# Layer 0 experts: 192 tokens through the dense tables, 64 by gathered rows, and modulation rows on column tiles

### What does this kernel compute?

```python
def peer_ffn(h, w_q, sub_keys, u_tab, v_tab):        # u_tab, v_tab: 16384 x 1024 float32
    q = (xb @ w_q).reshape(T, 8, 2, 128)
    s = einsum('thpd,hpnd->thpn', q, sub_keys)
    s1, i1 = top_k(s[:, :, 0], 16);  s2, i2 = top_k(s[:, :, 1], 16)
    top_s, pos = top_k(all 256 sums of a head, 16)    # 8 heads x 16 = 128 rows for each token
    idx = i1[...] * 128 + i2[...]
    g = softmax(top_s)
    act = gelu(einsum('thkd,td->thk', u_tab[idx], xb))
    return einsum('thk,thkd->td', g * act, v_tab[idx])
# per layer: ms = split(silu(c) @ w_mod[l] + b_mod[l], 6)
```

### What was edited?

- 192 tokens stay dense. U product: per block of 128 weights one matmul over 384 columns (high and low tokens side by side) and one over 192, where it was three over 256; VectorE adds the two halves (`hs`) before gelu. V product: ten matmuls of 512 columns for twelve.
- 24 groups are built per 16 steps for 32, so one or two groups per step, and `ohA` is kept for all 24 groups and made once. `wd` is laid out with the tokens of one step side by side.
- The other 64 tokens need 64 x 128 rows of each table. GpSimd gathers them in 64 sets of 128 rows per table, one set per step, U and V in turn. VectorE takes the dot products in even steps and, in odd steps, adds the scaled V rows to a sum `s_out`; ScalarE does gelu, weight and scaling. After the loop two pairs of matmuls join the side results.
- The table stream uses four half slots of the ring (four steps ahead, six before); the third slot holds two U and two V sets.
- Modulation rows: eight matmuls of 32 weight columns on four column tiles, with 4 partial rows added by the column step; the last jobs of layer 0's mixer (`mod0c`) run right after `mod0b`, and VectorE no longer takes two of the first four jobs.

```diff
+DENSE = 192
+SPARSE = T - DENSE
+SIDE = DENSE - P
+assert SPARSE == SIDE == P // 2
+PICKS = SIDES // 2 * TOPK
+ROWSETS = SPARSE * PICKS // P
+NG = DENSE // BUILD
+HALF = SLOT // 2
...
+def step_groups(n):
+
+    if n >= P - SLICE:
+        return []
+    return list(range(NG + NG * n // SLICE, NG + NG * (n + 1) // SLICE))
...
-        wd = sb("wd", [P, 2, T, SLICE])
+        wd = sb("wd", [P, 2, SLICE, DENSE])
...
+        def half_slot(n):
+            return ring[:, n % 4 // 2, HALF * (n % 2):HALF * (n % 2 + 1)]
+        def table(n):
+            return half_slot(n)[:, 0:D], half_slot(n)[:, D:2 * D]
+        def table_landed(eng, n):
+            eng.wait_ge(s("uv_landed%d" % (n % 4)), 16 * (n // 4 + 1))
...
+                if j == UV_END:
+                    for n in range(P):
+                        if n < 4:
+                            sp.wait_ge(s("slot_used"), TURN[UV_BEFORE[n // 2]] + 1)
+                        else:
+                            sp.wait_ge(s("u_lo"), n - 3)
+                            sp.wait_ge(s("v_lo"), n - 3)
+                        sp.dma_start(half_slot(n), io["uv"][n]).then_inc(s("uv_landed%d" % (n % 4)), 16)
...
+            def gather_u(q):
+                if q >= 2:
+                    pool.wait_ge(s("s_dotted"), q - 1)
+                pool.indirect_dma_start(s_u[q % 2], None, io["u_rows0"],
+                                        bass.IndirectOffsetOnAxis(ap=s_row[:, q:q + 1], axis=0)
+                                        ).then_inc(s("s_u_landed%d" % (q % 2)), 16)
+
+            def gather_v(q):
+                if q >= 2:
+                    pool.wait_ge(s("s_added"), q - 1)
+                pool.indirect_dma_start(s_v[q % 2], None, io["v_rows0"],
+                                        bass.IndirectOffsetOnAxis(ap=s_row[:, q:q + 1], axis=0)
+                                        ).then_inc(s("s_v_landed%d" % (q % 2)), 16)
+            nc.gpsimd.memset(s_out, 0.0).then_inc(s("s_cleared"), 1)
+            pool.wait_ge(s("slot_used"), TURN[UV_BEFORE[RING - 1]] + 1)
+            pool.wait_ge(s("s_rows"), 1)
+            for q in range(2):
+                gather_u(q)
+                gather_v(q)
             for n in range(P):
                 pool.wait_ge(s("v_hi"), n + 1)
-                nc.gpsimd.tensor_tensor(vs[:, n % 2, 1, :], table(JOB[("uv", 0)], n)[1],
-                                        vs[:, n % 2, 0, :].bitcast(F32), ALU.subtract).then_inc(s("v_lo"), 1)
+                nc.gpsimd.tensor_tensor(vs[:, n % 2, 1, :], table(n)[1], vs[:, n % 2, 0, :].bitcast(F32),
+                                        ALU.subtract).then_inc(s("v_lo"), 1)
+                q = n // 2
+                if n % 2 == 0 and q + 2 < ROWSETS:
+                    gather_u(q + 2)
+                if n % 2 == 1 and q + 2 < ROWSETS:
+                    gather_v(q + 2)
...
-                for k in range(KD):
-                    ins = mm(b[0:1, :], condT[:, k:k + 1], w[:, k, :], start=k == 0, stop=k == KD - 1)
-                    if k == 0 and job in ASIDE and n > 0:
-                        ins.then_inc(s("aside_used"), 1)
-                    if k == 0 and job not in ASIDE and stage != "mod0":
-                        hand_back(ins)
+                for half in range(2):
+                    for j in range(4):
+                        k = 4 * half + j
+                        ins = mm(b[32 * j:32 * j + 32, :], condB[:, k, :], w[:, k, :], start=half == 0, stop=half == 1)
+                        if k == 0 and job not in ASIDE and job > 0 and job != UV_END:
+                            hand_back(ins)
                 full(ins, g)
...
             adaln_jobs("mod0b")
+            adaln_jobs("mod0c")
...
+            b = bank_free(pe, "spread0", 0)
+            full(mm(b[:, 0:3 * PICKS].rearrange("p (n c) -> p n c", n=3), twice[P - SPARSE:P, :],
+                    picking[0].pick[P - SPARSE:P, :, :], start=True, stop=True), 0)
+            for h in range(2):
+                b = bank_free(pe, "spread0", 4 + 2 * h)
+                for k in range(4):
+                    for e in range(2):
+                        ins = mm(b[SPARSE * e:SPARSE * (e + 1), k * P:(k + 1) * P], hT[:, 4 * h + k, DENSE:T], ident[:],
+                                 start=True, stop=True)
+                full(ins, 4 + 2 * h)
...
+            def u_product(n, groups):
+
+                h = psum[:, HBANK[n % 2], 0:2 * DENSE].rearrange("p (c t) -> p c t", c=2)
+                for k in range(KD):
+                    u_hi, u_lo = (us[:, n % 2, a, k * P:(k + 1) * P] for a in range(2))
+                    mm(h, u_hi, xs[:, :, k, 0:DENSE], start=k == 0, stop=False, skip_group_check=True)
+                    ins = mm(h[:, 0], u_lo, xs[:, 0, k, 0:DENSE], start=False, stop=k == KD - 1, skip_group_check=True)
+                    if k == KD // 2 - 1 and groups:
+                        group(groups[0])
+                ins.then_inc(s("h_ready"), 1)
+
+            def v_whole_tile(n):
+                g_hi, g_lo = gs[:, n % 2, 0:P], gs[:, n % 2, DENSE + SIDE:2 * DENSE]
                 for h in range(2):
-                    ins = products(psum[:, 2 * t + h, :], [gs[:, n % 2, a, t * P:(t + 1) * P] for a in range(2)],
-                                   [vs[:, n % 2, b, 512 * h:512 * h + 512] for b in range(2)],
-                                   start, stop, used and h == 0)
-                    if stop:
-                        full(ins, 2 * t + h)
+                    v_hi, v_lo = (vs[:, n % 2, a, 512 * h:512 * h + 512] for a in range(2))
+                    out = psum[:, h, :]
+                    mm(out, g_hi, v_hi, start=n == 0, stop=False, skip_group_check=True)
+                    mm(out, g_hi, v_lo, start=False, stop=False, skip_group_check=True)
+                    ins = mm(out, g_lo, v_hi, start=False, stop=n == P - 1, skip_group_check=True)
+                    if n == P - 1:
+                        full(ins, h)
+
+            def v_side_tile(n):
+                for h in range(2):
+                    v_hi, v_lo = (vs[:, n % 2, a, 512 * h:512 * h + 512] for a in range(2))
+                    mm(psum[:, 2 + h, :], gs[:, n % 2, P:DENSE + SIDE], v_hi, start=n == 0, stop=n == P - 1,
+                       skip_group_check=True)
+                    ins = mm(psum[0:SIDE, 2 + h, :], gs[:, n % 2, P:DENSE], v_lo, start=False, stop=n == P - 1,
+                             skip_group_check=True)
+                    if n == P - 1:
+                        full(ins, 2 + h)
                 return ins
...
+                groups = step_groups(n)
                 pe.wait_ge(s("u_lo"), n + 1)
-                at_least(pe, "gelu_done", n - 1)
-                for k in range(KD):
-                    ins = products(psum[:, HBANK[n % 2], 0:T], [us[:, n % 2, a, k * P:(k + 1) * P] for a in range(2)],
-                                   [xs[:, b, k, :] for b in range(2)], k == 0, k == KD - 1)
-                    if k == KD // 2 - 1 and build:
-                        group(g)
-                ins.then_inc(s("h_ready"), 1)
+                at_least(pe, "h_summed", n - 1)
+                u_product(n, groups)
                 if n > 0:
                     v_waits(n - 1)
-                for t in range(TILES):
-                    used = t == 1 and n % 2 == 1 and n < P - 1
-                    if used:
-                        pe.wait_ge(s("v_lo"), n + 1)
-                    if n > 0:
-                        ins = v_tile(n - 1, t, start=n == 1, used=used)
-                        if t == TILES - 1:
-                            ins.then_inc(s("v_done"), 1)
-                    if build and t == 0:
-                        group(g + 1)
+                    v_whole_tile(n - 1)
+                if len(groups) > 1:
+                    group(groups[1])
+                if n > 0:
+                    v_side_tile(n - 1).then_inc(s("v_done"), 1)
             v_waits(P - 1)
-            for t in range(TILES):
-                v_tile(P - 1, t, stop=True)
+            v_whole_tile(P - 1)
+            v_side_tile(P - 1)
+            pe.wait_ge(s("h_summed"), P)
+            pe.wait_ge(s("joined_ready"), 1)
+            pe.wait_ge(s("side_copied"), 1)
+            pe.wait_ge(s("s_added"), ROWSETS)
+            for h in range(2):
+                b = bank_free(pe, "join0", 4 + h)
+                mm(b, joined[:, SIDE:SIDE + P], side_out[:, 512 * h:512 * h + 512], start=True, stop=False)
+                full(mm(b, joined[:, 0:P], s_out[:, 512 * h:512 * h + 512], start=False, stop=True), 4 + h)
...
+                if g == IN_ROWS:
+                    bank_full(dve, "mod1d", column_group("mod1d", 0))
+                if g < NG:
+                    V.tensor_tensor(ohA(g), places(rep16[:], P), tokens(0, P), ALU.is_equal)
...
+            def dot(q):
+                dve.wait_ge(s("s_u_landed%d" % (q % 2)), 16 * (q // 2 + 1))
+                V.scalar_tensor_tensor(s_u[q % 2], s_u[q % 2], 1.0, s_x, ALU.mult, ALU.mult,
```

(151 more changed lines are left out.)

148 lines of the change are left out of this document (67 added, 81 removed), and 2 rows, old and new, of the table STAGES.

### Where does the old version spend its time?

One profiled execution on the slowest core, in us unless ns is written; L12 is line 12 of the kernel. 1 busy time (PEld: TensorE's weight loads), 2 busy tenths in 40 slices (PEclk: granted clock), 3 DMA queues, 4 the chain that ended last, 5 costly groups with the idle time before them and its releaser, 6 DMA issues.

```text
span 2135.4 us, 31126 instructions; the slowest of 8 cores (2119.4 to 2135.4 us)
## 1 busy us (share of the span) xinstructions
PE 1904.1 (89%) x12208; PEld 1417.2 (66%) x12208; DVE 1440.5 (67%) x3211; ACT 670.8 (31%) x1286; POOL 777.2 (36%) x347
## 2 busy tenths in 40 slices
PE   4999889999989899999999999999997987775986
PEld 1824478888674488888888888888895854422332
DVE  3852745554358899999999999999744954164433
ACT  2412522223152144344334444333444411110000
POOL 0500031222061045555555555555443501104552
PEclk8986789999799789999999999999998998786998
DMA  9541200000455424444444444444456330336994
GB/s 297 178 172 52 79 1 1 1 1 11 158 195 200 159 80 158 159 158 158 155 151 151 153 150 153 157 159 158 163 193 200 119 119 0 150 126 212 333 321 161
DMA packets 35795, 304.34 MB, mean 143 GB/s; under 512 B 5869, under 2 KB 6638, under 8 KB 20546
## 3 DMA queue, kind: packets, MB, share of 16 engines
q1 hardware_dynamic: 20018, 244.67, 32.2%
q0 software_dynamic: 15632, 57.66, 8.4%
HBM read 301.75 MB, written 0.57 MB: 142 GB/s over the span
## 4 chain that ended last, share of the span: by engine, by line
PE 51%; DVE 17%; POOL 11%; ACT 9%; DMA 7%; issue 4%; SPq 0%; DVEq 0%; ACTq 0%; POOLq 0%
PE psum L973 16%; POOL vs L519 10%; PE psum L804 7%; PE psum L583 5%; DMA ring<-in_u_rows,shared 5%; DVE shared L1757 5%; PE psum L630 3%; ACT vs L2240 3%; DMA ring<-in_stream 2%; PE psum L638 2%; ACT us L2221 2%; PE psum L1100 2%; PE psum L1171 1%; PE psum L1228 1%; ACT shared L2243 1%
## 5 line engine op out<-in xcount | busy, mean ns | idle before, releaser
L519 POOL TENSOR_TENSOR vs<-ring,vs 128x1024 fp32r<-128x1024 f32 x128 | 476.3, 3721 | 486.2 <-ACT vs L2240 486.2
L973 PE MATMUL psum<-vs,gs 128*128 128x512 f32 x1536 | 403.7, 400 | 19.2 <-POOL vs L519 19.2
L973 PE MATMUL psum<-xs,us 128*128 128x256 f32 x3072 | 415.9, 286 | 0.6 <-ACT wd L2228 0.6
L973 PEld LDWEIGHTS psum<-xs,us 128*128 128x128 f32 x3072 | 394.5, 192 | 11.1 <-issue 0.6
L973 PEld LDWEIGHTS psum<-vs,gs 128*128 128x128 f32 x1536 | 272.9, 189 | 73.7 <-POOL vs L519 27.6
L1757 DVE TENSOR_TENSOR shared<-shared,wd 128x256 f32<-128x256 f32 x128 | 224.7, 1756 | 75.8 <-ACT shared L2243 75.8
L583 PE MATMUL psum<-ring,condT 128*1 128x512 f32 x352 | 170.4, 644 | 21.4 <-DMA ring<-in_stream 21.1
L1717 DVE TENSOR_TENSOR ohA<-rep,shared 128x1024 bf16<-128x1024 bf16 x256 | 174.2, 681 | 0.0
L1735 DVE TENSOR_TENSOR us<-ring,us 128x1024 fp32r<-128x1024 f32 x128 | 155.7, 1216 | 7.5 <-ACT us L2221 7.4
L1926 DVE SCALAR_TENSOR_TENSOR arena<-ring,psum 128x1024 f32<-128x1024 f32 x52 | 63.5, 1221 | 110.5 <-DMA ring<-in_u_rows,shared 96.7
L2240 ACT ACTIVATE vs<-ring 128x1024 fp32r<-128x1024 f32 x128 | 134.3, 1049 | 3.9 <-PE psum L973 3.8
(11 more groups left out here) (453 smaller groups left out, 2753.8 us busy)
## 6 DMA issues: line engine op xcount, KB each, us to landing
ring<-in_stream SPq DMA_DIRECT2D x114, 2048.0 KB, 9.5
ring<-in_dft SPq DMA_DIRECT2D x1, 2048.0 KB, 8.2
arena<-in_filter POOLq DMA_DIRECT2D x1, 1216.0 KB, 15.8
x<-in_x SPq DMA_DIRECT2D x1, 1024.0 KB, 20.3
shared<-in_masks SPq DMA_DIRECT2D x1, 1024.0 KB
arena<-in_window POOLq DMA_DIRECT2D x1, 1024.0 KB, 24.4
ring<-in_u_rows,shared POOLq DMA_INDIRECT x52
ring<-in_v_rows,shared POOLq DMA_INDIRECT x52
```

The lines of the kernel that those rows point to most:

```text
L519: nc.gpsimd.tensor_tensor(vs[:, n % 2, 1, :], table(JOB[("uv", 0)], n)[1], vs[:, n % 2, 0, :].bitcast(F32), ALU.subtract).then_inc(s("v_lo ...
L973: ins = mm(out, a[ka], b[kb], start=start and n == 0, stop=stop and n == 2, skip_group_check=True)
```

### How long did it take before?

| per step of the expert loop (1100 to 1500 us) | engine | times per step | mean ns of one |
|---|---|---|---|
| `us` low part (L1735) | VectorE | 1 | 1215 |
| `gw` = gelu x `wd` (L1757) | VectorE | 1 | 1914 |
| `ohA` one-hots (L1717) | VectorE | 2 | 680 |
| reduce into `wd` (L1730) | VectorE | 2 | 547 |
| `ohB` (L1721) | VectorE | 4 | 247 |
| `ohE` (L1715) | VectorE | 2 | 211 |
| `gs` low part (L1762) | VectorE | 1 | 413 |
| build matmuls (L954) | TensorE | 16 | 63.7 us busy in the window |
| high parts of U and V (L2221, L2240) | ScalarE | 1 each | 1046, 1047 |

### Faster or slower?

The edit hardly moved the run time (-0.37%).

The changed kernel takes 2133.74 us (median of 20 runs, 2127.17 to 2181.13) against 2142.46 us before; the ratio is 0.9963, with a 95% interval of 0.995 to 0.9977. The gain is 8.7 us where 152 were forecast, and the time lies outside the predicted range. A second, slower state of the program is left out of the ratios.

What follows compares the result with a forecast made beforehand. The prediction took the expert loop to set the time, with TensorE and VectorE nearly full and four resources at 5.1 to 5.5 us per step after the change. Its sum was 2142 - 122 - 35 - 9 + 15 = 1991 us; range 1930 to 2075.

Steps and rivals of the forecast that it cites:

- the expert loop: Expert loop: 5.8 us for a step with builds and 5.2 for the last 16, 733 us, so 122 us less.
- VectorE's new pass over 1024 gathered elements: Expert loop, VectorE: an added pass over 1024 elements, put at 1.2 us, like `us`.
- imperfect overlap: Expert loop: four resources at 5.1 to 5.5 us, each in strict order, taken as 5.8 us for a step with builds.
- the saved one-hots: Expert loop, VectorE: `ohA` goes, 1.36 us less per step.
- the quarter less of building: Expert loop, VectorE: the builds shrink by a quarter, 0.6 us less per step.
- GpSimd's own term: Expert loop, GpSimd: needs 3.9 us plus an issue of 0.94, about 5.1 us per step.
- TensorE's saving: Expert loop, TensorE: U, V and builds fall to 2.45 + 2.65 + 0.81 for 7.53, factor 0.785, about 5.2 us per step.
- The gate product: Expert loop, VectorE: `gw` falls from 1.91 us, put down to the 64-byte stride of `wd`, to some 0.35.
- modulation rows: Outside the loop: rows of 7 to 9 us shorten on four column tiles, part then waits for its 2 MB; 35 us less.
- the groups built ahead of the loop: Ahead of the expert loop: eight fewer groups give 9 us.
- the side tokens: Outside the loop: spreading the side tokens, the join and later weights of layer 1 cost about 15 us.
- The one way of ending slower that I had named: Expert loop: stream and gathers get only some 200 GB/s; step 7.9 us, kernel about 2265 us; slower by over 0.3%: 0.06.

### Why the prediction failed

**Main cause.** The forecast took the expert loop from 855 us to 733 by adding up each engine's durations. It measured 837, which is 104 of the 143 us by which the kernel missed the forecast sum of 1991. The term that failed is VectorE's new pass over 1024 gathered elements: I put it at 1.2 us, like the pass of the same size that makes `us`, and it took 2.5. What I missed is that a VectorE pass with two operands in SBUF (the on-chip memory that the engines read) and GpSimd's pass for the low part of V do not run at the same time. One of the new passes (a dot product or a sum) starts inside GpSimd's pass in every step and stands still until it has ended. With that GpSimd pass cut to 128 columns and nothing else changed, the VectorE passes fell to 1.21 us, the loop to 671 us and the kernel from 2133.7 to 1973.9 us (0.9199 of the kernel before, for 0.9963). With the VectorE passes cut to 128 columns instead, they still lasted 1.56 us, up to GpSimd's end, and the kernel took 2024.8 us. This agrees with the Trainium skill, "SBUF — State Buffer", section "SBUF: two separate sides", which calls the pair of ports that the two engines share an exclusive lock that whichever starts first holds for the whole instruction; in the trace a VectorE sum that started at 1208.88 us ended 1.08 us after GpSimd's pass of 1207.80 to 1210.29, while reductions that read PSUM kept their 0.55 us inside it. The recorded starts do not always tell which engine has to wait: in the kernel before, GpSimd waited about 1.5 us of its 3.9, and three of the VectorE passes that it waited for began after its recorded start, in an unbroken run.

**The step's limit is a ring.** The forecast put TensorE, VectorE, GpSimd and the transfers at 5.1 to 5.5 us per step each and the step at 5.8, which leaves 0.3 us for imperfect overlap. The steps with builds took 6.5. The held pass closes a ring: GpSimd's pass, the VectorE pass held until its end, gate product, ScalarE's high parts of `gs`, U and V, GpSimd's next pass. It takes 6.22 and 6.78 us in turn. Two steps took 13.00 us with builds and 13.00 us without, though VectorE has some 1.8 us less to do per step without them. So the saved one-hots (1.36 us per step) and the quarter less of building bought nothing. With the VectorE passes cut to 128 columns, they ended 0.14 us behind GpSimd's pass for 1.08, and the step fell by 0.9 us. GpSimd's own term was wrong the other way: I had about 5.1 us for a pass of 3.9 and an issue of 0.94 (their sum is 4.8), and 1.5 of the 3.9 was waiting; it measured 2.49 and 0.96.

**TensorE's saving was real and unused.** I took TensorE's work to fall to 0.785 of what it was, 5.2 us per step. That was borne out when GpSimd's pass was short: the loop of 671 us is 5.24 us per step, with TensorE busy 661 of 667 us. In the changed kernel TensorE waited instead.

**The gate product was misread.** The product of gelu and gates, `gw`, took 1.91 us; I put that down to a 64-byte stride and expected 0.35 us from the new layout. It did fall to 0.35 us, mainly for another reason: it now follows a pass that has already waited for GpSimd. The kernel before with the new layout alone kept 1.49 us and took 2120.6 us for 2146.0 beside it (ratio 0.9877, 0.9854 to 0.9901): the stride was worth about 0.17 us per step, most of the rest was waiting. Had I laid its start and end beside GpSimd's (it ended 0.45 us after GpSimd's each time), the main cause would have been on the table before the run: a wait inside a duration moves to the next operation of the same kind, it isn't removed.

**Outside the loop: 12 us lost where 29 were to be gained.** The forecast had 35 us less for modulation rows, 9 less for the groups built ahead of the loop and 15 more for the side tokens. The first two failed, and the third is measured only in part.
- Modulation rows did become shorter. At a granted clock of 1.00 (the higher level, 2.4 GHz) a job of eight matmuls took 7.03 us before and 1.92 us on four column tiles. But the seven jobs now stand in front of attention, and the last five start 6.2 to 7.3 us apart, at the pace of their 2 MB pieces. Behind such waits the granted clock was 0.50 (1.2 GHz) and the same job took 3.64 us. First the kernel before, then the changed one:

```profile
113.41 7.03 PE L583 MATMUL psum<-ring,condT 128*1 128x512 f32 x16
```

```profile
110.28 1.92 PE L671 MATMUL psum<-ring,condB 128*32 128x512 f32 x16
...
144.21 3.64 PE L671 MATMUL psum<-ring,condB 128*32 128x512 f32 x16 [6.90 <-DMA ring<-in_stream]
...
158.28 3.64 PE L671 MATMUL psum<-ring,condB 128*32 128x512 f32 x16 [3.15 <-DMA ring<-in_stream]
```

  The column step, which now adds four partial rows, also grew, from 0.4 us to between 1.05 and 1.87 us per job.

  Attention starts at 178.6 us for 162.5. Where the four jobs had been, VectorE's work on the decays ran beside them and now sets the time alone; before, it stood idle only 10.5 us there, released by a GpSimd memset that had waited for the jobs. Scans start at 282.8 for 281.0 us. With the four jobs put back they started at 269.9 us, but the time of that kernel, 0.9986 of the kernel before (0.9947 to 1.0025), is too uncertain to tell whether the move costs anything in the end.
- Eight groups fewer ahead of the loop should have saved 9 us. The one-hots of the last two groups were put into spare columns with a stride of 1024 bytes between neighbouring elements, and took 4.7 us each for 0.69 (VectorE's timeline of the changed kernel):

```profile
756.00 0.69 DVE L1826 TENSOR_TENSOR row<-rep,shared 128x1024 bf16<-128x1024 bf16 x1
...
757.15 4.73 DVE L1826 TENSOR_TENSOR arena<-rep,shared 128x1024 bf16<-128x1024 bf16 x1
```

- Spreading and joining the side tokens had 15 us allowed. The join stands for 6.6 us between the loop's end (1605.9 us) and the gate's matmuls (1612.5), where nothing stood before, and the stretch from the loop's end on is 4.8 us longer in all. What the spreading ahead of the loop costs was not measured apart; with everything else there, that stretch is 5.2 us longer.

**What held.** The transfers did not bind: 241 GB/s in the loop, and 294 GB/s once the step was shorter, and in 400 us of the changed kernel's loop ScalarE stood idle before its U parts for 1 us in all. The one way of ending slower that I had named, too little bandwidth for stream and gathers, was the wrong one. The sign was right, its size was not: 0.4% for 7.1%.

### What carries over to other kernels?

Before adding up an engine's durations, compare the ends of its long operations with the ends of the other engine's: an operation that always ends the same short time after another engine's is waiting inside its duration, and the wait survives any change to its own size or layout. New VectorE work on two SBUF operands is priced with GpSimd's pass beside it; look for the place where GpSimd is idle. Reductions that read one operand from PSUM were not held; whether a pass with one of its two operands in PSUM would be held beside GpSimd's, no run here tried. And when several in-order engines hand work to each other every step, follow the ring once around: here it was 6.5 us while the fullest engine, TensorE, had 5.2 us of work per step.

### What did the runs show of the hardware?

- A VectorE addition over 128 elements lasted 1.56 us when it started 1.08 us into a GpSimd pass of 2.50 us; over 1024 elements it took 1.21 us alone and 2.5 held. Reductions from PSUM (0.55 us) were not held. When GpSimd's pass came inside an unbroken run of VectorE passes with two SBUF operands, GpSimd waited for the end of the run: 3.9 us for a pass of 2.41.
- A bf16 one-hot of 1024 elements took 0.69 us into adjoining elements and 4.7 us into elements 1024 bytes apart, while a float32 read with a 64-byte stride cost only about 0.17 us for 256 elements.
- Eight float32 matmuls of 512 columns took 1.92 us on four column tiles and 7.03 us one after the other, both at a granted clock of 1.00, and 3.64 us on four tiles at 0.50. (In the first 36 us of the changed kernel three such jobs show 3.64 us with a recorded clock of 1.00; that stays open.) The Trainium skill, "TensorE: Matmul & The Clock Gate", section "Why this matters for your kernels", says that matmuls with small outputs at separate 32-partition starts run at the same time; the trace agrees, with a factor of 3.7.
- Float32r matmuls of 384 and 192 columns ran at nearly the rate of those of 256: a pair of them (576 columns) every 0.285 us in the changed kernel's timeline, which is 0.50 ns per column, against 12 matmuls of 256 in 1.59 us before, 0.52 ns with the last one's tail.
